# One whole block pair in every feed-forward layer, and feed-forward norms by products with ones and Ln/Exp

**Trace summary.** How to read it: one execution, slowest core, us unless ns; L and a number is a source line. 1 busy time by engine, 2 the same in 40 slices (tenths; PEclk the granted TensorE clock), 3 DMA queues, 4 the chain that set the end, 5 groups by cost and what they waited for, 6 DMA issues and landing times.

```text
span 1770.0 us, 26240 instructions
## 1 busy us (share of the span) xinstructions
PE 1759.2 (99%) x10680; PEld 1527.0 (86%) x10680; DVE 1295.2 (73%) x1794; ACT 950.3 (54%) x1442; POOL 203.7 (12%) x223
## 2 busy tenths in 40 slices
PE   9999999999999999999999999999999999999998
PEld 7877788999999887787899999977777899999997
DVE  6878568888786765646888787689767487776765
ACT  6645444655555544755465555552567455454454
POOL 0001220110111200002011110103001101111110
PEclk9999999999999999999999999999999999999999
DMA  6221223654545342212364554443221236555442
GB/s 250 72 90 66 71 95 108 155 138 137 143 127 136 89 158 99 96 49 93 98 178 113 154 127 140 111 119 107 73 96 50 103 99 151 135 143 143 109 141 73
DMA packets 61623, 205.19 MB, mean 116 GB/s; under 512 B 7344, under 2 KB 9520, under 8 KB 53184
## 3 DMA queue, kind: packets, MB, share of 16 engines
q1 hardware_dynamic: 38832, 162.55, 27.6%
q0 software_dynamic: 17280, 31.46, 10.0%
q10 hardware_dynamic: 5392, 9.51, 1.7%
HBM read 169.38 MB, written 2.13 MB: 97 GB/s over the span
## 4 chain that ended last, share of the span: by engine, by line
PE 89%; DVE 6%; ACT 3%; issue 1%; DMA 1%; ACTq 0%; DVEq 0%; POOL 0%; SPq 0%
PE ps L1846 31%; PE ps L1497 17%; PE ps L1872 16%; PE ps L1411 6%; PE ps L1536 4%; PE ps L1659 2%; PE ps L1704 2%; PE ps L1556 2%; PE ps L1684 2%; PE ps L1895 2%; DVE WL L2531 1%; PE ps L1743 1%; PE ps L1724 1%; PE ps L1913 1%; ACT WH L1986 1%
## 5 line engine op out<-in xcount | busy, mean ns | idle before, releaser
L1846 PE MATMUL ps<-hH,WH 128*128 128x256 f32 x896 | 253.9, 283 | 0.8 <-ACT held L2063 0.8
L1846 PE MATMUL ps<-hH,WL 128*128 128x256 f32 x896 | 254.0, 283 | 0.0
L1846 PE MATMUL ps<-hL,WH 128*128 128x256 f32 x896 | 253.9, 283 | 0.0
L2553 DVE TENSOR_TENSOR WL<-raw,WH 128x1024 fp32r<-128x1024 f32 x138 | 168.2, 1220 | 113.1 <-ACT WH L1997 113.1
L2531 DVE TENSOR_TENSOR WL<-raw,WH 128x1024 fp32r<-128x1024 f32 (+1 forms) x137 | 167.5, 1260 | 89.3 <-ACT WH L1986 88.9
L1497 PE MATMUL ps<-hH,WH 128*128 128x512 f32 x528 | 208.7, 395 | 0.3 <-DVE WL L2531 0.3
L1497 PE MATMUL ps<-hH,WL 128*128 128x512 f32 x528 | 205.9, 390 | 0.0
L1497 PE MATMUL ps<-hL,WH 128*128 128x512 f32 x528 | 205.9, 390 | 0.0
L3288 POOL DMA_DIRECT2D X<-sq x120 | 104.8, 959 | 866.3 <-ACT sq L2052 864.4
L1846 PE MATMUL ps<-TH,WL 128*128 128x256 f32 x672 | 190.5, 283 | 0.0
L1846 PE MATMUL ps<-TL,WH 128*128 128x256 f32 x672 | 190.4, 283 | 0.0
(11 more groups left out here) (442 smaller groups left out, 3897.7 us busy)
## 6 DMA issues: line engine op xcount, KB each, us to landing
raw<-in_wall SPq DMA_DIRECT2D x166, 512.0 KB, 4.3
raw<-in_wall SPq DMA_DIRECT2D x65, 1024.0 KB, 4.8
X<-sq POOLq DMA_DIRECT2D x120, 256.0 KB, 4.0
bias<-in_bias ACTq DMA_DIRECT2D x12, 256.0 KB, 3.0
raw<-in_wall SPq DMA_DIRECT2D x8, 256.0 KB, 7.0
X<-in_xt SPq DMA_DIRECT2D x8, 256.0 KB, 7.8
CB<-rows ACTq DMA_DIRECT2D x8, 256.0 KB, 3.4
out_y<-X SPq DMA_DIRECT2D x8, 256.0 KB, 2.2
```

Of the source, the lines that this page charges most:

```text
L1846: mm = e.matmul(ps[b][:, 256 * u:256 * u + 256], ww[:, p, 128 * u:128 * u + 128], x, start=(opens and p == 0 and u == 0 and n == 0), stop= ...
L2553: e.tensor_tensor(L, chunk_src(c), H.bitcast(F32), ALU.subtract).then_inc(*mark("wl", "c", c))
```

**Starting point.**

| what | value |
|---|---|
| median of 3 runs | 1770.98 us (1770.57 to 1772.02) |
| profiled execution | 1771.75 us, span 1770.0 us |
| PE busy | 1759.2 us, 99% |
| PEld busy | 1527.0 us, 86% |
| DVE busy | 1295.2 us, 73% |
| ACT busy | 950.3 us, 54% |
| POOL busy | 203.7 us, 12% |
| granted TensorE clock, mean | 0.998 |
| chain that ended last | PE 89%, DVE 6%, ACT 3%, issue 1%, DMA 1% |

**Task.**

```python
def rmsnorm(x, g):
    x32 = x.astype(jnp.float32)
    y = x32 * lax.rsqrt(jnp.mean(x32 * x32, axis=-1, keepdims=True) + EPS)
    return (y * g.astype(jnp.float32)).astype(x.dtype)

def conv_ffn(h, w_up, conv_w, conv_b, w_down):       # layers 0 and 1
    u, g = jnp.split(h @ w_up, 2, axis=-1)
    g = causal_dwconv(g, conv_w, conv_b)
    return (jax.nn.silu(g) * u) @ w_down

# layer 2, in second_block; its norm has eps 1e-5
h2 = rmsnorm_2(x, norm2_g[l])
g = jnp.einsum('bsd,df->bsf', h2, w_gate[l])
u = jnp.einsum('bsd,df->bsf', h2, w_up[l])
x = x + jnp.einsum('bse,ed->bsd', jax.nn.silu(g) * u, w_down[l])
```

**Change tried.** Layers 0 and 1 compute one block pair whole instead of two, so the second pair goes through the seven products. Layer 2 gets the row form of the norm that layers 0 and 1 had: high and low part of the sum of squares times a matrix of ones, instead of column sums, a root of four columns and a spread. In all three norms the inverse root is Exp(-0.5 Ln(.)) on ScalarE; before, it was Sqrt on ScalarE and a reciprocal of 128x512 on VectorE in layers 0 and 1. The convolution taps and the Silu of the whole pair, its scaling and its low parts are put after the first products. The functions called (`row_low`, `row_sums`, `put`, `later`) are in the code above; the diff is whole but for headers.

```diff
--- before.py
+++ after.py
@@ -32,7 +32,7 @@
 WINO = (0, 1, 2)
 PRODUCTS = (1, 5, 6, 3, 7, 2, 4)
 NSU = 11
-WHOLE = (2, 2, 1)
+WHOLE = (1, 1, 1)
 CHUNK = 1024
 W_SLOTS = 2 * NCV
 BEHIND_HALF = {(1, 0): (("last_sums", 0),), (1, 1): (("last_spread", 0),), (1, 2): (("store", 0), ("store", 1))}
@@ -335,9 +335,10 @@
 
 OUT_ORDER = {"A": ([6, 7, 0, 1, 2, 3, 5, 4], 5), "B": ([6, 7, 0, 1, 2, 3, 4, 5], 6),
              "C": ([4, 5, 0, 1, 2, 3, 6, 7], 6)}
-ROW_NORMS = ("ffn0", "kv", "ffn1")
+ROW_NORMS = ("ffn0", "kv", "ffn1", "n2")
 NEXT_NORM = {"A": "ffn0", "B": "ffn1", "C": "n2"}
 FFN_NORMS = ["ffn0", "ffn1", "n2"]
+EXP_NORMS = ("ffn0", "ffn1", "n2")
 WINO_OF = {FFN_NORMS[i]: i for i in WINO}
 
 
@@ -617,29 +618,18 @@
         def half(m, n, x):
             put("fm_half", f"g{i}", m, n, 128 * (m % 2), st, x)
 
-        if st in ROW_NORMS:
-            put("row_split", st)
+        put("row_split", st)
         n = take()
-        if st in ROW_NORMS:
-            put("sqrt_table", st)
+        put("root_table", st)
         whole("g", 0, n)
-        if st in ROW_NORMS:
-            put("wtS", i, 1)
-            half(1, n, 0)
-            put("row_sums", st, 60)
-            put("wtL", i, 1)
-            half(1, n, 1)
-            put("row_inverse", st)
-            put("wtB", i, 2)
-            put("wtS", i, 2)
-        else:
-            put("rstd_first", st, 61)
-            put("wtS", i, 1)
-            put("wtL", i, 1)
-            put("wtB", i, 2)
-            put("wtS", i, 2)
-            whole("g", 1, n)
-            put("rstd_second", st)
+        put("wtS", i, 1)
+        half(1, n, 0)
+        put("row_sums", st, 61 if i == 2 else 60)
+        put("wtL", i, 1)
+        half(1, n, 1)
+        put("wtB", i, 2)
+        put("row_inverse", st)
+        put("wtS", i, 2)
         done.add(n)
         if WHOLE[i] == 1:
             sum_ahead(i)
@@ -661,9 +651,6 @@
         done.add(n)
         if WHOLE[i] == 1:
             conv_ahead(len(UNITS))
-            for m in (0, 1):
-                put("wt0", f"g{i}", m)
-            put("wy0", i, 0)
         conv_ahead(len(UNITS))
         if WHOLE[i] == 2:
             put("wtS", i, 3)
@@ -689,8 +676,12 @@
             conv_ahead(len(UNITS))
         if WHOLE[i] == 2:
             later([], [("wu0", f"u{i}", 3)], [("wt7", i)], [("wlast", i, 1)])
+        elif i == 2:
+            later([("wt0", f"g{i}", 0), ("wt0", f"g{i}", 1), ("wt7", i)], [("wy0", i, 0), ("wu0", f"u{i}", 0)],
+                  [("wu0", f"u{i}", 1)], [("wlast", i, 0)])
         else:
-            later([("wt7", i)], [("wu0", f"u{i}", 0)], [("wu0", f"u{i}", 1)], [("wlast", i, 0)])
+            later([("wt7", i)], [("wt0", f"g{i}", 0), ("wt0", f"g{i}", 1)], [("wy0", i, 0), ("wu0", f"u{i}", 0)],
+                  [("wu0", f"u{i}", 1)], [("wlast", i, 0)])
         for x in SEQUENCE[i]:
             conv_ahead(len(UNITS))
             if x[0] == "d":
@@ -720,7 +711,7 @@
             pop()
         hread = ("wq", i, NSU - 1, 4)
         if i == 2:
-            put("sqrt_table", "last")
+            put("root_table", "last")
         for mg in (0, 1):
             n = ROLE[i, "T", mg]
             now["unit"] = n + 1
@@ -752,7 +743,7 @@
                 fm(1, acts, f"u{i}", "u", m0=2 * j)
             hread = now["tile"]
             if i == 2 and half:
-                put("sqrt_table")
+                put("root_table")
             for mg in range(2):
                 k0 = 0
                 for gi, nk in enumerate(ks):
@@ -859,7 +850,7 @@
         put("res_last", "ffn0")
 
     ffn(0, "ffn0", "kv")
-    put("sqrt_table", "kv")
+    put("root_table", "kv")
     _, n = ITEMS[now["conv"]]
     put("conv", n, 0)
     put("row_split", "kv")
@@ -1337,7 +1328,7 @@
 
         def r_ready(name):
 
-            return ("rrow" if name in ROW_NORMS + ("n1", "join") else "Rsb"), name
+            return ("rrow" if name in ROW_NORMS + ("n1", "join") and name not in EXP_NORMS else "Rsb"), name
 
         def normed(st, k):
 
@@ -2019,10 +2010,10 @@
                 elif what == "wg0":
                     name, m = a
                     i, st, u = int(name[1]), m // 2, m % 2
-                    w.wait_ge(*at("wg", name, m))
-                    if st:
-                        w.wait_ge(*at("wg", "L", i, st - 1))
                     if i < 2:
+                        w.wait_ge(*at("wg", name, m))
+                        if st:
+                            w.wait_ge(*at("wg", "L", i, st - 1))
                         e.activation(yz[:, u, :], gs[:, u, :], ACT.Identity, bias=col(f"fb{i}", m),
                                      scale=col(f"fw{i}", 44 + m)).then_inc(*mark("wsilu", "tap", i, st, u))
 
@@ -2031,6 +2022,8 @@
                     i, st, u = int(name[1]), m // 2, m % 2
                     if i < 2:
                         w.wait_ge(*at("wg", "tap", i, st, u, 2))
+                    else:
+                        w.wait_ge(*at("wg", name, m))
                     e.activation(yz[:, u, :], (gs if i == 2 else yz)[:, u, :], ACT.Silu).then_inc(
                         *(mark("wsilu", i, st) if u else mark("wsilu", "one", i, st)))
 
@@ -2094,8 +2087,8 @@
                     w.wait_ge(*at("gwD", "A"))
                     e.dma_start(graw[:, :, :], gatew[:, 72:136].rearrange("p (k c) -> p k c", k=8)).then_inc(s_gw, 16)
 
-                elif what == "sqrt_table":
-                    e.activation(small[:, 62:63], small[:, 60:61], ACT.Sqrt).then_inc(
+                elif what == "root_table":
+                    e.activation(small[:, 62:63], small[:, 60:61], ACT.Ln if a[0] in EXP_NORMS else ACT.Sqrt).then_inc(
                         *mark("rsq", "table", a[0]))
 
                 elif what == "mem_load":
@@ -2144,8 +2137,13 @@
                     w.wait_ge(*at("sums", a[0]))
                     for x in R_USED[a[0]]:
                         w.wait_ge(*at(*x))
-                    e.activation(Rsb[:, :], ps[BANK[("rs", a[0])]][:, :], ACT.Sqrt, bias=small[:, eps:eps + 1],
-                                 scale=1.0 / 1024).then_inc(*mark("rsq", a[0]))
+                    e.activation(Rsb[:, :], ps[BANK[("rs", a[0])]][:, :], ACT.Ln if a[0] in EXP_NORMS else ACT.Sqrt,
+                                 bias=small[:, eps:eps + 1], scale=1.0 / 1024).then_inc(*mark("rsq", a[0]))
+
+                elif what == "row_inverse":
+                    if a[0] in EXP_NORMS:
+                        w.wait_ge(*at("rsq", a[0]))
+                        e.activation(Rsb[:, :], Rsb[:, :], ACT.Exp, scale=-0.5).then_inc(*mark("Rsb", a[0]))
 
                 elif what == "last_sums":
                     h = a[0]
@@ -2492,7 +2490,7 @@
 
                 for x in RCOL_USED[name]:
                     w.wait_ge(*at(*x))
-                w.wait_ge(*at("rrow", name))
+                w.wait_ge(*at(*r_ready(name)))
                 for i in range(4):
                     c = slice(128 * i, 128 * i + 128)
                     mark_i = mark("rcol", name) if i == 3 else mark("rcolh", name, i)
@@ -2738,8 +2736,9 @@
                     row_low(accL, acc, accH, a[0])
 
                 elif what == "row_inverse":
-                    w.wait_ge(*at("rsq", a[0]))
-                    e.reciprocal(Rsb[:, :], Rsb[:, :]).then_inc(*mark("rrow", a[0]))
+                    if a[0] not in EXP_NORMS:
+                        w.wait_ge(*at("rsq", a[0]))
+                        e.reciprocal(Rsb[:, :], Rsb[:, :]).then_inc(*mark("rrow", a[0]))
                     if a[0] == "kv":
                         row_columns("kv")
 
@@ -3382,7 +3381,7 @@
                   "n1": [("wg", "r", 1, 10), ("wg", "y", 1, 10)], "n2": [("linR", "fk", 3)],
                   "last": [("fg", "g2", 21), ("fy", 2, 21)]}
         RCOL_USED = {"mix0": [], "kv": [("vev", "vA", 2, 2)], "n1": [("vev", "vB", 2, 2)],
-                     "n2": [("vev", "fv", 2, 1)], "last": [("spread", "n2")]}
+                     "last": [("vev", "fv", 2, 1)]}
 
         SQ_USED = {("ffn0", 1): [("cvD", "k", 5, 3)], ("ffn0", 2): [("cvD", "k", 4, 3)],
                    ("ffn1", 1): [("accP", "kv", 7)], ("ffn1", 2): [("accP", "kv", 6)],
```

**Outcome.** Run time stayed within half a per cent, up by 0.4%.

The changed kernel took 1778.45 us (median; 1777.64 to 1778.99) against 1771.43 us: a ratio of 1.004, 95% interval 1.0029 to 1.0051. It became slower by 7.0 us. The profiled execution took 1778.71 us, its span is 1777.0 us.

The account below looks back on a forecast made before the run. TensorE was taken to bound the kernel; savings of 3.2 + 1.2 + 0.8 = 5.2 us gave 1765.8, against VectorE waits of half a microsecond to one. Forecast: 1766.4 us, 1764.6 to 1770.6 in 8 cases of 10.

Parts of the forecast that it names:

- TensorE's own saving: First two layers: seven products of narrow matmuls (20.2 us) for a whole pair (21.8 us) save 1.6 us each, 3.2 together.
- the column sums and the spread: Last layer's norm: these leave the chain (0.79 and 0.89 us), two products with ones enter (0.45 us); 1.2 us less.
- The 0.8 us in layer 1: Second layer: TensorE's one wait on a vector-and-scalar chain; with the reciprocal moved to ScalarE, up to 0.8 us may return.
- The step that failed: VectorE, stretch from 260.7 to 350.1 us: busy some 82 of 88 us, so waits of half a microsecond to one in all.
- the Silu's move: Whole pair's Silu put after the first products: with the table loads it touches only ScalarE, 57% busy there.
- The prediction's strongest way to the other side: VectorE falls behind in both layers' first products, 4 to 5 us each, ending at 1775; a slower kernel had 0.08.

**Why the prediction was wrong: VectorE meets a deadline, not a mean.**

The main cause: in layers 0 and 1, TensorE reaches the first down product before VectorE and ScalarE have made its operand FL (the low part of the whole pair's hidden values) and the copies of product results (`held`) that free TensorE's banks. With the whole pairs put back to two (their taps and Silu then stand ahead of the products) and the rest of the change kept, the kernel took 1768.86 us, 1.8 less than the kernel before on the same chip (95% interval 0 to 3.4); with the whole change it took 1778.45, 7.0 more than before. With one whole pair and its taps and Silu ahead of the products it took 1778.82 us, so their place is not what costs. So the second pair's move to the seven products costs some 9 us, and the rest of the change gives about 2.

**TensorE's own saving was sized rightly.** The prediction took 1.6 us per layer from 227 ns for a matmul of 512 columns and 120 ns for one of 256. The rows after have the same costs: 23.03 us for 192 narrow ones. The saving itself lies under the waits and was not measured apart.

**Layer 2 was right in kind.** The prediction had 1.2 us less for the column sums and the spread. From the first gate matmul to the end of the first down product the layer went from 46.5 to 45.7 us, 0.8 less. A new wait of 0.3 us for a low part took most of the rest.

**The 0.8 us in layer 1 came back, but only with two whole pairs.** The prediction let up to 0.8 us return there, a wait for one of ScalarE's copies. With two whole pairs and the new norms it was gone; with the whole change 4.7 us of waits stand in its place.

**The step that failed** is the one that turned VectorE's load into waits. The prediction added up VectorE's busy time over the 88 us of the first three pairs, got 82, and concluded waits of half a microsecond to one in all. The sum was good: VectorE was busy 80.5 us there.

```profile
260.17:304.31 44.14, 39.72 (x242) 35.52 (x242) 37.70 (x47) 28.22 (x36) 1.29 (x1) 0.99 0.28 95
260.17:355.76 95.59, 91.16 (x603) 84.33 (x603) 80.50 (x91) 58.18 (x74) 8.39 (x9) 0.96 0.41 115
```

These are windows of the changed kernel in layer 0: length, then busy time of PE, PEld, DVE, ACT and POOL, clock, DMA. The first ends where the first down product starts. What counted is that product's deadline. Before, TensorE had 44.0 us of work ahead of it, two whole pairs, and came to it at 304.68 without a wait:

```profile
260.71 5.44 PE ps L1497 x24
...
304.68 5.44 PE ps L1872 x24
```

After, it had one whole pair, 22.0 us (260.17 to 282.20), and six products of 2.88 us, 17.3 us, together 39.3: by this sum it would have come to the down product at 299.5. FL was there at 304.2, because 37.7 us of its work stood ahead, and some 6.6 us of waits between the engines:

```profile
DVE WL L2551 <- ACT WH L1988: 4.0, 3, 1.6
DVE TL L2581 <- ACT TH L2001: 0.9, 1, 0.9
DVE accL L2486 <- ACT accH L2133: 0.7, 1, 0.7
DVE X L2993 <- PE ps L1402: 0.5, 1, 0.5
DVE WL L2529 <- ACT WH L1977: 0.3, 1, 0.3
DVE Tf L2563 <- ACT Tf L1995: 0.2, 1, 0.2
```

The change took 4.7 us of TensorE's work from ahead of the first down product and none of VectorE's: the reciprocal and the second pair's conversions left, the sums and conversions for the products came. VectorE's busy time (the third busy time of a row) in these 44 us, first before, then after:

```profile
260.70:304.70 44.00, 44.00 (x196) 36.45 (x195) 36.15 (x45) 21.92 (x29) 1.29 (x1) 1.00 0.36 129
```

```profile
260.20:304.20 44.00, 39.69 (x242) 35.49 (x240) 37.57 (x47) 28.19 (x36) 1.29 (x1) 0.99 0.28 95
```

Hence 4.4 us of waits in layer 0 and 4.7 in layer 1, where the prediction had at most one in all.

The waits between the engines are part of it. ScalarE runs in the order of its steps; this is its stretch of layer 0, and the last bracket of a row says how long it stood and for what:

```profile
288.77 1.28 ACT L2027 ACT_TABLE_LOAD   x1
291.74 0.64 ACT L2027 ACTIVATE yz<-yz 128x512 f32<-128x512 f32 x1 [1.68 <-DVE yz L2607]
293.18 0.63 ACT L2027 ACTIVATE yz<-yz 128x512 f32<-128x512 f32 x1 [0.81 <-DVE yz L2607]
293.72 1.04 ACT L1988 ACTIVATE WH<-raw 128x1024 fp32r<-128x1024 f32 x1
294.66 0.58 ACT L2056 ACTIVATE held<-ps 128x512 f32<-128x512 f32 x1
```

The Silu waits for VectorE's taps, and the high part of the next chunk and the copy that TensorE waits for stand behind it. The prediction said that the Silu's move touched only ScalarE, at 57% busy; an engine with time to spare still delays others through its order. With the Silu behind that copy, the kernel took 1776.56 us, 5.3 more than before instead of 7.0, and TensorE waited 8.0 us for FL alone, where it had waited 4.8 for FL and 4.6 for copies. With the taps and the Silu ahead of all products it took 1778.82 us, with one wait in each layer, 3.9 and 5.8 us, in place of two. The order for the most part moves the wait, and VectorE's work for the most part sets its size. With the norms of the kernel before, a reciprocal of 3.3 us on VectorE in place of the Exp on ScalarE, one whole pair and the taps ahead of the products, the copy that TensorE waited for in layer 0 came 2.9 us later than with the new norms and all else alike in that layer. With the 3.0 us of shifted taps left out of the changed kernel, the first down product started 2.7 us earlier. Both fit a stretch that VectorE bounds. Leaving out the taps also took away a hand-over from VectorE to ScalarE, so the share of the waits between the two engines is not shown apart.

**The clock was left out.** After the waits the granted clock fell from 1.00 to 0.50 and 24 down products took 8.55 us instead of 5.47: 3.1 us in layer 0. In layer 1 the clock was 0.66 over 5 us, which is 1.7 us lost (an estimate, 0.34 of 5 us). The Trainium skill's page "TensorE: Matmul & The Clock Gate", "Part 1: The HAM clock gate", names two levels, 1.2 and 2.4 GHz, and a fall for an engine that stood idle. The trace agrees, with 0.50 after a stretch in which TensorE had worked 1.99 of 5 us.

**The sum, with what was measured.** Layer 0: 4.4 of waits, 3.1 of clock, less 1.6 saved, is 5.9; measured 6.2. Layer 1: 4.7 less 0.8 of waits, 1.7 of clock, less 1.6, is 4.0; measured 3.9. Layer 2: -0.8. That is 9.3; some 2 us came back elsewhere, and 7.0 are left. 0.5 of them lie ahead of layer 0 and 0.2 at the end. 0.5 each came back at the last 96 down matmuls of layers 0 and 1, which in layer 0 take 21.8 us where they took 22.2: before, and also with two whole pairs and the new norms, TensorE stops there for 0.2 us for a low part, and with one whole pair it does not. The remaining 0.5 lie ahead of layer 2, where a wait of 0.3 us for a low part of the weights is gone. No run tests these apart.

The prediction's strongest way to the other side was this mechanism, with 1775 us and 4 to 5 us in each of two layers. The waits have that size, 4.4 and 4.7 us; the clock is the main part of what lay beyond its time. It had got too small a chance because the load was judged by a mean.

What stays open: how much of the 4.4 and 4.7 us a better order of both engines could remove. The Silu behind the copy gave 1.7 us, and the first down product behind the last of the seven gave 1.9 (5.1 above the kernel before), with 3.6 us of new waits for copies in place of 4.8 for FL. The 95% intervals of both overlap with that of the changed kernel, and part of each gain is the clock.

**What to carry to other kernels.**

When a change shortens the bounding engine's stretch, list the first thing that engine needs after it, and compare the time at which it will ask with the time at which the feeding engines can have it: their work ahead of that point plus their waits for each other. A busy share over a longer window does not show that. Small savings on a fully busy TensorE (here 1.6 us per layer) are easily outweighed, since a few microseconds of waits can also take its clock down.

**What the runs showed of the hardware that was not expected.**

- The clock's fall does not follow from the length of the wait alone. With the Silu behind the copy, one wait of 3.0 us in layer 0 left the clock at 1.00, while one of 4.7 in layer 1 took it to 0.61. In the changed kernel 1.4 and 3.0 us, with work between, took it to 0.50. With the taps left out, one wait of 2.1 us in layer 0 took it to 0.71 over 5 us, and 24 down products took 7.33 us. The windows of layer 0 (clock third from the right), first with the Silu behind the copy, then with the taps left out:

```profile
300.00:305.00 5.00, 2.30 (x10) 1.95 (x11) 4.81 (x5) 2.65 (x4) 0.00 (x0) 1.00 0.38 128
```

```profile
300.00:305.00 5.00, 3.36 (x9) 2.67 (x10) 4.96 (x6) 1.59 (x2) 0.00 (x0) 0.71 0.34 105
```

- A matmul of half the columns costs more than half: 120 ns for 256 columns, 227 for 512. Seven products in place of eight therefore save 7% of TensorE's time for a pair, 20.2 us for 21.8, and not an eighth.
- Ln and then Exp needed a table load each: ScalarE's rows of the changed kernel have one at 266.08 ahead of Ln and one at 271.23 ahead of Exp, 1.28 us each, with one short scaling step between the Ln of the sums and the second load. The Trainium skill's page "ScalarE: Activation LUTs", section "Table sets: the hidden batching unit", has one load for ln followed by exp. The trace differs here, and the measurement decides. It cost nothing that shows: the kernel with the new norms and two whole pairs took 1.8 us less than the one before, with an interval that reaches from 0 to 3.4.
